# A mask and two rows spread over the partitions by matmuls of depth one

## The diff under test

The mask is loaded as one row of 4 KB on one partition, at the head of ScalarE's queue. Matmuls of depth one (a row of ones, of value 1/1024, against the mask's row) spread it over the partitions into three PSUM banks after the warm-up, which has 10 matmuls in place of 18; VectorE copies it out, times 1024, behind its last split of x. The closing norm's gain and shift are loaded as one 8 KB row on one partition, spread by two matmuls each at the head of the feed-forward segments 2 and 3, and copied out by ScalarE after the gelu of these segments.

```diff
+MASK_COLS = ((0, S), (S, 2 * S), (2 * S, 2 * S + 1))
-WARM = 18
+WARM = 10
+B_MASK = (5, 6, 4)
+B_ROWS = 2
...
+            rows_in = t3("rows_in", [1, 2, D])
...
             for _ in range(WARM):
                 mm(ps[:, 7, 0:P], ident[:, :], ident[:, :], start=True, stop=True)
+            pe.wait_ge(ones_ready, 1)
+            pe.wait_ge(mask_loaded, 16)
+            for bank, (c0, c1) in zip(B_MASK, MASK_COLS):
+                mm(ps[:, bank, 0:c1 - c0], ones[0:1, :], mask[0:1, c0:c1], start=True, stop=True).then_inc(mask_spread, 1)
...
                 if (what, c) == ("short", 0):
                     pe.wait_ge(xw_ready, len(X_PIECES))
+                    pe.wait_ge(mask_ready, len(MASK_COLS))
...
+            def spread(r):
+                if r == 0:
+                    pe.wait_ge(rows_loaded, 16)
+                else:
+                    pe.wait_ge(rows_ready, 1)
+                for h in range(2):
+                    last = mm(ps[h * OWN:(h + 1) * OWN, B_ROWS, 0:HALF], ones[0:1, 0:OWN], rows_in[0:1, r, h * HALF:(h + 1) * HALF],
+                              start=True, stop=True)
+                last.then_inc(rows_spread, 1)
             for s in range(NSEG):
+                if 2 <= s < 4:
+                    spread(s - 2)
                 ffn_gate(s, range(1))
...
+            act.dma_start(mask[0:1, :], masks).then_inc(mask_loaded, 16)
             split_x(0)
             split_lru(0)
             for i in range(1, len(X_PIECES)):
                 split_x(i)
             split_lru(1)
             first_exp()
-            act.dma_start(mask[:, :], masks.broadcast_to([P, 2 * S + 1])).then_inc(mask_loaded, 16)
...
-            for r, halves in enumerate((ln_gain, ln_shift)):
-                for i in range(2):
-                    act.dma_start(halves[i * OWN:(i + 1) * OWN, :],
-                                  rows[r:r + 1, i * HALF:(i + 1) * HALF].broadcast_to([OWN, HALF])).then_inc(rows_loaded, 16)
+            act.dma_start(rows_in[:, :, :], rows).then_inc(rows_loaded, 16)
+            def spread_rows(r):
+                act.wait_ge(rows_spread, r + 1)
+                fn((ln_gain, ln_shift)[r], ps[:, B_ROWS, 0:HALF], ACT.Copy, scale=float(D)).then_inc(rows_ready, 1)
...
                 gelu(s)
+                if 2 <= s < 4:
+                    spread_rows(s - 2)
...
             for i in range(1, len(X_PIECES)):
                 split_x(i)
+            for i, (bank, (c0, c1)) in enumerate(zip(B_MASK, MASK_COLS)):
+                dve.wait_ge(mask_spread, i + 1)
+                v.tensor_scalar(mask[:, c0:c1], ps[:, bank, 0:c1 - c0], float(D), None, ALU.mult).then_inc(mask_ready, 1)
             split_lru(1)
...
-                    dve.wait_ge(mask_loaded, 16)
+                    dve.wait_ge(mask_ready, len(MASK_COLS))
...
-            dve.wait_ge(rows_loaded, 64)
+            dve.wait_ge(rows_ready, 2)
```

More of the change, by code:

```diff
@@ L294, in build @@
         mask_loaded = sem("mask_loaded")
+        mask_spread = sem("mask_spread")
+        mask_ready = sem("mask_ready")
+        ones_ready = sem("ones_ready")
         memt_loaded = sem("memt_loaded")
@@ L383, in build @@
         rows_loaded = sem("rows_loaded")
+        rows_spread = sem("rows_spread")
+        rows_ready = sem("rows_ready")
         stats_ready = sem("stats_ready")
@@ L996, in _ @@
                 v.memset(t[:, :, 0:PAD], 0.0)
-            v.memset(ones[:, :], 1.0 / D)
+            v.memset(ones[:, :], 1.0 / D).then_inc(ones_ready, 1)
             v.memset(ones_k[:, :], 1.0 / P)
@@ L1387, in lay_out @@
         "params": par,
-        "rows": np.stack([a["ln3_g"], a["ln3_b"]]).reshape(2, D),
+        "rows": np.stack([a["ln3_g"], a["ln3_b"]]).reshape(1, 2, D),
     }
```

## The program it belongs to

```python
# the recurrence; the first position of the sequence is special
mult = jnp.sqrt(-jnp.expm1(2.0 * log_a))
mult = jnp.where(is_first, 1.0, mult)
bterm = mult * (i * u)
h = associative_scan(h_t = a_t * h_{t-1} + bterm_t)
...
# the end of the layer
ffn = (gelu(gate) * (x @ w_ffn_up)) @ w_ffn_down
x = layer_norm(DN_ALPHA * x + ffn, ln3_g, ln3_b)   # y * g + b, per channel
```

## Baseline

| what | value |
|---|---|
| time, three runs | 338.46, 338.64, 346.57 us; median 338.64 |
| the profiled execution | 338.82 us; span of its slowest core 337.0 us |
| spans of the eight cores | 333.4 to 337.0 us |
| granted TensorE clock, median of each die | 0.945 and 0.892 of full speed |
| busy shares of the span | TensorE 92%, VectorE 42%, ScalarE 38% |
| HBM read | 102.88 MB; all DMA 308 GB/s on average |
| mask: issue to landing | one transfer, 512.5 KB, 10.9 us (issued at 18.32 us) |
| gain and shift rows | four transfers of 128 KB, 8.2 and 9.7 us |
| TensorE's waits for streamed tiles | 1.4 us in all, 2 waits, the longest 1.1 us |
| mask multiply on VectorE, 128x512 | 0.684 us each, the first at 54.1 us |

### Profiler output for the unedited kernel

How to read it: one execution, slowest core, us unless ns; L and a number is a source line. 1 busy time by engine, 2 the same in 40 slices (tenths; PEclk the granted TensorE clock), 3 DMA queues, 4 the chain that set the end, 5 groups by cost and what they waited for, 6 DMA issues and landing times.

```text
span 337.0 us, 9945 instructions; the slowest of 8 cores (333.4 to 337.0 us)
## 1 busy us (share of the span) xinstructions
PE 310.9 (92%) x4482; PEld 266.2 (79%) x4482; DVE 143.0 (42%) x300; ACT 128.6 (38%) x237; POOL 12.6 (4%) x42
## 2 busy tenths in 40 slices
PE   6898879999997998989989999799999999999992
PEld 6676768989887897889889999699997576585751
DVE  2565356678768376781323632310352211202203
ACT  4523727677573737830204521212043311303220
POOL 0052000000000000000001000000020000000000
PEclk9798888888898798999965999899999889888899
DMA  7999999999999999999999999989999999999971
GB/s 209 300 296 307 339 324 302 342 318 317 340 322 313 326 308 328 327 328 335 314 325 327 336 335 328 279 301 272 325 326 292 343 327 325 332 327 315 317 258 31
DMA packets 28601, 103.78 MB, mean 308 GB/s; under 512 B 3216, under 2 KB 3344, under 8 KB 28304
## 3 DMA queue, kind: packets, MB, share of 16 engines
q1 hardware_dynamic: 27808, 100.01, 91.9%
q10 hardware_dynamic: 752, 3.15, 3.1%
HBM read 102.88 MB, written 0.26 MB: 306 GB/s over the span
## 4 chain that ended last, share of the span: by engine, by line
PE 80%; DMA 6%; DVE 5%; issue 3%; SPq 2%; ACT 2%; DVEq 0%
PE ps L509 43%; PE ps L728 7%; PE ps L703 7%; PE ps L523 7%; DMA ring<-in_stream 6%; PE ps L524 6%; PE ps L525 6%; PE ps L712 2%; SPq L472 2%; PE ps L601 1%; DVE hst L1074 1%; SPq L477 1%; DVE binp L1073 0%; DVE mult L1071 0%; DVE mult L1070 0%
## 5 line engine op out<-in xcount | busy, mean ns | idle before, releaser
L509 PE MATMUL ps<-act,ring 128*64 128x68 f32 (+1 forms) x1600 | 79.3, 240 | 3.4 <-issue 2.7
L509 PEld LDWEIGHTS ps<-act,ring 128*64 128x64 f32 (+1 forms) x1600 | 76.8, 153 | 6.5 <-issue 4.5
L509 PEld LDWEIGHTS ps<-xw,ring 128*64 128x64 f32 x1536 | 52.8, 152 | 10.7 <-issue 9.0
L509 PE MATMUL ps<-xw,ring 128*64 128x68 f32 x1536 | 54.7, 239 | 7.0 <-issue 5.5
L523 PE MATMUL ps<-x_hi,lw_hi 128*128 128x512 f32 x64 | 27.5, 430 | 4.6 <-DVE lw_lo L1004 4.4
L525 PE MATMUL ps<-x_hi,lw_lo 128*128 128x512 f32 x64 | 27.1, 424 | 0.0
L524 PE MATMUL ps<-x_lo,lw_hi 128*128 128x512 f32 x64 | 26.9, 421 | 0.0
L523 PEld LDWEIGHTS ps<-x_hi,lw_hi 128*128 128x128 f32 x64 | 13.6, 212 | 9.0 <-DVE lw_lo L1004 3.8
L1036 DVE SCALAR_TENSOR_TENSOR u<-ps,par,u 128x511 f32<-128x511 f32 (+2 forms) x24 | 18.0, 748 | 4.2 <-ACT u L843 3.6
L703 PE MATMUL ps<-ring,act 128*64 128x512 f32 x72 | 18.3, 642 | 0.0
L947 ACT ACTIVATE gs<-ps 128x264 f32<-128x264 f32 (+1 forms) x6 | 2.2, 372 | 36.7 <-PE ps L509 36.7
(11 more groups left out here) (198 smaller groups left out, 457.4 us busy)
## 6 DMA issues: line engine op xcount, KB each, us to landing
ring<-in_stream SPq DMA_DIRECT2D x154, 512.0 KB, 18.8
more<-in_stream SPq DMA_DIRECT2D x30, 512.0 KB, 16.3
ring<-in_xt SPq DMA_DIRECT2D x3, 512.0 KB, 7.8
ring<-in_gates SPq DMA_DIRECT2D x2, 512.0 KB, 18.6
mem_t<-in_memt ACTq DMA_DIRECT2D x1, 1024.0 KB, 10.8
mem_n<-in_memn ACTq DMA_DIRECT2D x1, 1024.0 KB, 15.5
mask<-in_masks ACTq DMA_DIRECT2D x1, 512.5 KB, 10.9
ring<-in_xt SPq DMA_DIRECT2D x2, 256.0 KB, 9.5
```

Of the source, the lines that this page charges most:

```text
L509: ins = mm(o[c:c + cols], w[:, c:c + cols], rhs, start=first, stop=last)
```

## Forecast, written ahead of the run

The prediction took HBM arrivals to bound the start and TensorE the rest. Minus 1.1 to 1.4 us at the start, 0 for the rows and plus 1.1 us for added matmuls gave 338.2 us, between 335.8 and 341.0.

## Measured

Faster: a run takes 1.3% less time than it did.

The change made the kernel faster by about 1.35%: 334.14 us (median of four runs, 333.35 to 335.58) against 338.46 and 338.64 us; the ratio is 0.9865, with a 95% interval of 0.983 to 0.990.

The account below looks back on a forecast made before the run.

Parts of the forecast that it names:

- the rows' transfer at 250 us: Closing norm's gain and shift, 0.5 MB at about 250 us: delays nothing as TensorE waits for no tile there; saving worth 0.
- the two waits for tiles near 30 us: TensorE's waits of 0.35 and 1.08 us during the mask's flight; a tile landing 1.7 us sooner gains 1.1 to 1.4 us.
- TensorE sets the pace: After the start, TensorE and not HBM was taken to bound the kernel; only 1.4 us of waits for streamed tiles.
- The size of the transfers: Mask's 512.5 KB and the rows' 0.5 MB, each about 1.7 us of transfer at 308 GB/s.
- The start: Up to about 35 us: bound by what lands from HBM; removing the mask's transfer brings the chain forward 1.1 to 1.4 us.
- The warm-up and the mask's matmuls: At the start: ten warm-up matmuls take 3.1 us, two mask matmuls 1.25 us each, ending near 7.2 us.
- the copies: VectorE's copies of the mask, about 1.4 us, fit into its 1.85 us wait before the second split.
- The third chunk's projection: Matmuls at 34.81 us, behind the gates' read and third weight tile's split, come 1.1 to 1.4 us sooner.
- The late row: Mask's row lands at about 9 us, first real matmul waits some 2.5 us, clock falls: 342 us; over 2% slower given 0.04.
- The added matmuls: Feed-forward stage: four 512-column matmuls at 0.26 us each add about 1.1 us to TensorE's path.

## Afterwards

### Why the prediction was partly wrong

**The main cause.** In the kernel before, transfers bind the cores that are granted a clock of 0.92 or more, from the first tiles to the last, and the change takes 1.04 MB of transfers out. Those had occupied all 16 DMA engines of a core for 4.0 us on average (3.1 to 5.4 us; 10.4 us of ScalarE's queue before and 6.0 after on the slowest cores), and the stream ended sooner: after 300 us the DMA engines were busy for 2.6 us less on the cores with like clocks (23.6 and 21.0 us) and for 3.8 us less on average of all eight. The time of the slowest core fell by 4.5 us. With the same transfers put back into tiles that nobody reads, the cores took 331.6 us, and 331.5 before the change: without the saved traffic nothing is left. With only the rows changed the cores gained 1.5 us, with only the mask changed 1.6 us; run side by side, the changed kernel's cores were 3.9 us shorter than those of the kernel before, and 4.4 us shorter where the clock was 0.96 or more.

**The step that failed.** The forecast was 338.2 us, close to no change. That the time stays within 2% was right, but 334.14 us lies below the low end of 335.8. The forecast said that the rows' transfer at 250 us "delays nothing: TensorE waits for no tile there, and its saving is worth 0", and it counted the mask's transfer only by the two waits for tiles near 30 us; after the start, it said, TensorE sets the pace. All this came from the waits table of one core, the slowest one, whose only line for tiles is

```profile
PE ps L509 <- DMA ring<-in_stream: 1.4, 2, 1.1
```

(1.4 us in total, two waits, the longest 1.1 us). That core had a clock of 0.888, and its chain of waits was 80% TensorE; the cores of the other die were held by something else. The list of cores of the kernel before:

```profile
core 0: 336.8 us, clock 0.936
core 1: 335.0 us, clock 0.948
core 2: 336.3 us, clock 0.942
core 3: 333.4 us, clock 0.950
core 4: 336.2 us, clock 0.897
core 5: 335.2 us, clock 0.897
core 6: 335.9 us, clock 0.884
core 7: 337.0 us, clock 0.888
```

Cores with a clock about 6% higher took as long, which by itself suggests that TensorE does not hold them. The waits table of core 0 of the same execution (total, times, longest, in us) names what does:

```profile
PE ps L509 <- DMA ring<-in_stream: 3.1, 5, 1.2
...
PE ps L703 <- DMA ring<-in_stream: 2.5, 2, 2.1
...
PE ps L728 <- DMA more<-in_stream: 0.6, 3, 0.3
```

That is 6.2 us on core 0, and 6.6, 8.2 and 7.4 us on cores 1 to 3, most of it in the feed-forward stage; the slowest core had its 1.4 us before 31 us. The windows of core 0 (clock, DMA share and GB/s are the last three columns) show DMA engines busy all the time, in the middle too, where no core waits for a tile:

```profile
34.00:100.00 66.00, 62.44 (x1032) 54.31 (x1032) 45.90 (x84) 44.74 (x70) 0.00 (x0) 0.97 1.00 328
...
150.00:250.00 100.00, 96.09 (x1368) 93.68 (x1365) 30.79 (x79) 24.35 (x57) 5.54 (x10) 0.90 1.00 324
250.00:300.00 50.00, 50.00 (x718) 33.02 (x716) 10.91 (x29) 12.61 (x33) 0.00 (x0) 0.93 1.00 325
```

As these engines never stand idle, what is taken out ahead moves every later tile, and the wait shows only where the lead of the ring is used up, at the end. A transfer of 1 MB added at 160 us, where nothing waits for it, cost an estimated 2.4 to 3.7 us. The share alone does not tell which cores are bound: cores 4 to 7, which hardly waited for tiles, had 0.98 to 1.01 from 34 to 300 us too.

The Trainium skill, "Perfetto Trace Analysis", in "Identifying the Most-Contended Engine", says that busy matmuls are no good measure of how near TensorE is to its limit. The trace agrees as far as it bears on this: TensorE was busy for 90% of the span of core 0 (302.6 of 336.8 us), and that core waited for tiles at its end. The Trainium skill, "HBM Reference", in "Specifications (TRN2)", gives about 358 GB/s to each core when both of a pair stream. In the rows above it was 324 to 328 GB/s at a share of 1.00; the trace decides, and the DMA engines had no idle time left well below the page's figure.

**The size of the transfers.** The forecast put each half at 1.7 us by the average rate of 308 GB/s. With only one half changed, the time on the DMA engines shows the mask's broadcast at 1.9 us and the rows' at 2.2 us.

**The start.** Its steps were mostly right, one of them by luck. The warm-up and the mask's matmuls ended at 7.4 us (forecast 7.2), but the ten warm-up matmuls took 3.85 us where 3.1 was forecast and the mask's 2.09 us where 2.5 was: two errors that cancel. Ten matmuls were priced by the average of eighteen, and the first ones are slower (0.42 us for the median record of the ten, 0.275 us for that of the eighteen). TensorE then still waited 2.40 us for the first split, the copies took 1.34 us (forecast 1.4) in a wait of VectorE, and the two waits for tiles went. The third chunk's projection, which was to come 1.1 to 1.4 us sooner, came 0.5 us sooner on average of the eight cores. So most of the 1.6 us that the mask alone gave probably came not by the waits near 30 us, but by the earlier end of the stream. The late row that was named as the way to a slower kernel did not come: TensorE went from the warm-up to the mask's matmuls without a wait.

**The added matmuls.** Mis-sized by nearly a factor of two: 1.1 us forecast, 2.0 us measured (1.00 us for each spreading). A matmul of float32 is two records in the trace (x4 for the two matmuls of a spreading), and the 0.26 us that the forecast took for a matmul, from 4.20 us for 16 records, was the price of one record. It did not show in the time, as far as cores bound by transfers have the room: core 0 of the changed kernel still waits 7.2 us for tiles (6.2 before, at a lower clock). On cores at a lower clock it should take from the gain, which was 2.9 us at 0.92 to 0.945 and 4.4 us at 0.96 and up; that the matmuls are the reason for any of this difference was not tried.

**What stays open.** How much of the 4.5 us by which the slowest core fell is the clock: the slowest core of the execution before had 0.888, that of the execution after 0.936, and the comparison at like clocks, 3.9 us, is from other runs. The level of the time differs between chips (the kernel before, on cores at 0.92 and up: 331.5 and 330.0 us of span). The changed kernel and the single halves were not run on the same chip, so that the halves add up is seen only by comparing each with the kernel before on its own chip: 1.5 + 1.6 against 3.9 us.

### What to carry to other kernels

Where the DMA share is 1.00 in every stretch and some cores wait for tiles at the end, a byte taken out can be worth its transfer time even where nobody waits for it; look for that share before calling a transfer hidden. Read the waits of a core on each die and of different clocks, not of the slowest core alone: two cores with unlike clocks and like spans are probably held by different things. Price a transfer by the time of its packets and not by its bytes: 3.15 MB less of the stream, in the same number of shorter packets, took only 4.1 us off the DMA engines. And ask how near the next limit is: with those 4.1 us gone the changed kernel's cores got only 2.5 us shorter, and on the ones with the lower clocks the DMA engines then stood idle for up to 9% of a stretch, while TensorE was busy for 97% of it.

### What was not expected of the hardware

A transfer that spreads one row over the partitions took more of the DMA engines for each byte than a plain one. The broadcasts of the mask and the rows took 4.0 us on average of eight cores for 1.04 MB, about 260 GB/s; the 1 MB load added in the middle, 8 KB to each partition, raised ScalarE's queue from 6.0 us to 9.2 us on average, 3.2 us for 1.05 MB, about 325 GB/s, which is also the rate of the stream (100.01 MB in 308.7 us). It may not be the spreading that costs. The rows took 2.2 us for 0.52 MB in 318 packets, 1.6 KB each, and short packets cost more for each byte here: eight tiles of the stream loaded to a quarter, 3.15 MB less in the same number of packets, saved 4.1 us, where 9.7 us would go by the stream's rate. The mask took 1.9 us for 0.52 MB in 142 packets, as long as the stream's, where 1.6 us would go by that rate; shares are printed to a tenth of a per cent, about 0.3 us for one core, so this last difference is rough.
